# A four-layer float32 kernel: x laid out by features for the opening, rope scores by four heads, two VectorE steps moved

## The diff under test

Some inputs are rearranged on the host before the launch, into additional input tensors: x by features in four quarters, the first attention's input weight by blocks of columns, the first norm's gain and the small parameters by columns, and the spatial weights transposed. In the opening x is loaded once by features for the products, each quarter ahead of the matching quarter of the value block, and once by tokens for the residual, later. The transposes of x, the gain, the parameters and the spatial weights on TensorE go, with their copies out of PSUM. The value product goes quarter by quarter for both token tiles; the blocks after it are split in halves. In latent attention the rope scores of four heads are made together, ahead of the plain scores of their two pairs, one in each 32-row group; the rope part of the last query block is made between the first scores and the first transposes; the loop goes by two pairs. VectorE splits the second block of the feed-forward after the ab mixer in two halves inside the entry of that layer (enter_deferred); the key's rope in latent attention comes after the second latent norm.

```diff
+        x_cols = swa_pT.rearrange("p a b c -> p (a b c)")[:, 0:KT * SEQ].rearrange("p (k t c) -> p k t c", k=KT, t=NT)
...
-                sp.dma_start(ws[:], t_in["ab_ws_2"][0].rearrange("g t s -> t g s")).then_inc(S["ws_loaded"], 16)
+                sp.dma_start(wsT[:], t_in["ws_cols"]).then_inc(S["ws_loaded"], 16)
...
-            w = t_in["swa_w_in"][0]
-            for i, ch in zip((5, 4, 0, 1, 2, 3), sched["swa_in"]):
-                if ch.index == 0:
-                    for q, done in enumerate((S["head_loaded"], S["head1_loaded"], S["head2_loaded"], loaded[ch.slot])):
-                        k = slice(2 * q, 2 * q + 2)
-                        sp.dma_start(view(w_raw, ch)[:, k], cols(w, i * CW, CW)[:, k]).then_inc(done, 16)
-                    sp.dma_start(x_res[:, 1], t_in["x"][0, P:SEQ]).then_inc(S["x1_loaded"], 16)
-                    continue
+            w = t_in["swa_w_in_blocks"]
+            head = sched["swa_in"]
+            for q, done in enumerate((S["head_loaded"], S["head1_loaded"], S["head2_loaded"], loaded[head[0].slot])):
+                k = slice(2 * q, 2 * q + 2)
+                sp.dma_start(x_cols[:, k], t_in["x_quarters"][q]).then_inc(S[f"xq{q}_loaded"], 16)
+                if q:
+                    sp.dma_start(view(w_raw, head[0])[:, k], w[5][:, k]).then_inc(done, 16)
+            for half, done in enumerate((S["head3_loaded"], loaded[head[1].slot])):
+                k = slice(4 * half, 4 * half + 4)
+                sp.dma_start(view(w_raw, head[1])[:, k], w[4][:, k]).then_inc(done, 16)
+            for t, done in enumerate((S["head4_loaded"], loaded[head[2].slot])):
+                sp.dma_start(x_res[:, t], t_in["x"][0, t * P:(t + 1) * P]).then_inc(S[("x0_loaded", "x1_loaded")[t]], 16)
+                k = slice(4 * t, 4 * t + 4)
+                sp.dma_start(view(w_raw, head[2])[:, k], w[0][:, k]).then_inc(done, 16)
+            for i, ch in zip((1, 2, 3), head[3:]):
                 if ch.index == SLOTS:
                     small_inputs()
-                load(ch, cols(w, i * CW, CW))
+                load(ch, w[i])
...
+            def head_x_high(q):
+                act.wait_ge(S[f"xq{q}_loaded"], 16)
+                for k in (2 * q, 2 * q + 1):
+                    last = act.activation(xT_hi[:, :, k, :], x_cols[:, k], ACT.Copy, scale=gain_cols[:, k:k + 1])
+                last.then_inc(S["xTh_ready"], 1)
...
-            for p in range(PAIRS):
-                probabilities(p)
-                if p >= 2 and p % 2 == 0:
-                    denominators(p // 2 - 1)
-                if p >= 3 and p % 2 == 1:
-                    output_high(p // 2 - 1)
-                if p in (1, 3):
-                    high_half(o[1], p // 2)
+            probabilities(0)
+            rope_raw(1)
+            probabilities(1)
+            high_half(o[1], 0)
+            high_half(o[1], 1)
+            for n in range(1, QUADS):
+                probabilities(2 * n)
+                probabilities(2 * n + 1)
+                denominators(n - 1)
+                output_high(n - 1)
             split[0] = o[1].index + 1
...
-            def enter_deferred(use, n, then):
+            def enter_deferred(use, n, then, second=None):
+
+                def part(half):
+                    if half == 0:
+                        dve.wait_ge(S["hi_done"], second.index + 1)
+                    k = slice(4 * half, 4 * half + 4)
+                    return dve.tensor_tensor(view(w_lo, second)[:, k], view(w_raw, second)[:, k],
+                                             view(w_hi, second)[:, k].bitcast(F32), ALU.subtract)
 
                 for j in range(2):
                     add_residual(n, 0, (j,))
                     gained(n, 0, j)
+                if second:
+                    part(0)
                 transposed_low(use, 0, (0,))
                 add_residual(n, 1, (0,))
                 gained(n, 1, 0)
...
                 add_residual(n, 1, (1,))
                 gained(n, 1, 1)
                 transposed_low(use, 1)
+                if second:
+                    part(1).then_inc(S["lo_done"], 1)
+                    split[0] += 1
...
-            low_upto(o[1].index + 1 + SLOTS)
             dve.wait_ge(S["ab_r2_ready"], NT)
-            enter_deferred(3, 4, sched["ffn2a"][2].index + 1)
+            enter_deferred(3, 4, sched["ffn2a"][2].index + 1, second=sched["ffn2a"][1])
...
             latent_norm(0)
+            latent_norm(1)
             rope_key(0)
-            latent_norm(1)
             low_values(0)
...
+            maxima(1)
+            rope_cos(1)
+            transposed_p(0)
             rope_sin(1)
-            maxima(1)
-            for p in range(PAIRS):
-                if p % 2:
-                    reciprocals(p // 2)
-                transposed_p(p)
-                if p >= 2 and p % 2 == 0:
-                    output(p // 2 - 1)
-                if p + 2 < PAIRS:
-                    maxima(p + 2)
-                if p >= 3 and p % 2 == 1:
-                    output_low(p // 2 - 1)
-                if p in (2, 4):
-                    low_half(o[1], p // 2 - 1)
+            for n in range(1, QUADS):
+                reciprocals(n - 1)
+                maxima(2 * n)
+                maxima(2 * n + 1)
+                transposed_p(2 * n - 1)
+                if n < 3:
+                    low_half(o[1], n - 1)
+                output(n - 1)
+                transposed_p(2 * n)
+                output_low(n - 1)
             split[0] = o[1].index + 1
+            reciprocals(QUADS - 1)
+            transposed_p(PAIRS - 1)
...
-            def head_transposes(t):
-                pe.wait_ge(S[("x0_loaded", "x1_loaded")[t]], 16)
-                for q in range(4):
-                    if t:
-                        pe.wait_ge(*quarter("head_xl", "xTl_ready", 0, q))
-                    for i in range(2):
-                        k = 2 * q + i
-                        last = pe.transpose(quarter_bank(q)[:, i * P:(i + 1) * P], x_res[:, t, k * P:(k + 1) * P], ident[:])
-                    last.then_inc(quarter("head_t", "t_psum", t, q)[0], 1)
...
+            def head_values(q):
+                pe.wait_ge(S["xTl_ready"], q + 1)
+                if q < 3:
+                    pe.wait_ge(S["head_lo"], q + 1)
+                else:
+                    arrived(c[0])
                 hi, lo = view(w_hi, c[0]), view(w_lo, c[0])
                 for k in (2 * q, 2 * q + 1):
-                    last = product(bank[5][:, t * CW:(t + 1) * CW], xT_hi[:, t, k, :], xT_lo[:, t, k, :], hi[:, k, :], lo[:, k, :],
-                                   k == 0, k == KT - 1)
+                    for t in range(NT):
+                        last = product(bank[V_TILE[t]][:, 0:CW], xT_hi[:, t, k, :], xT_lo[:, t, k, :], hi[:, k, :], lo[:, k, :],
+                                       k == 0, k == KT - 1)
                 return last
 
-            head_transposes(0)
-            for q in range(3):
-                head_values(0, q)
-            head_transposes(1)
-            head_values(0, 3)
             for q in range(4):
-                last = head_values(1, q)
+                last = head_values(q)
             last.then_inc(S["mm_done"], 1)
             pe.wait_ge(S["head_lo"], 4)
...
-            pe.wait_ge(S["consts_ready"], 2)
-            pe.wait_ge(S["small_loaded"], 64)
-            pe.transpose(bank[0][:, 0:48], prows, ident[0:48, 0:48]).then_inc(S["params_psum"], 1)
-            pe.wait_ge(S["ws_loaded"], 32)
-            for g in range(BG):
-                last = pe.transpose(bank[3][:, g * P:(g + 1) * P], ws[:, g, :], ident[:])
-            last.then_inc(S["wsT_psum"], 1)
...
+            def ropes(n):
+                if n == 0:
+                    pe.wait_ge(S["c_krT_ready"], 1)
+                    pe.wait_ge(S["c_qn_ready"], 2)
+                else:
+                    pe.wait_ge(S["c_probs"], 8 * n)
+                if n % 2 == 0:
+                    pe.wait_ge(S["c_rope_ready"], n // 2 + 1)
+                for t in range(NT):
+                    for i in range(4):
+                        at = slice(CR * i, CR * i + CR)
+                        pe.matmul(bank[4 + i][:, t * SEQ:(t + 1) * SEQ], c_qr[at, n, t * P:(t + 1) * P], c_kr[at, :],
+                                  start=t == 0, stop=False)
+
             def scores(p):
-                if p == 0:
-                    pe.wait_ge(S["c_krT_ready"], 1)
-                    pe.wait_ge(S["c_qn_ready"], 1)
-                if p == 1:
-                    pe.wait_ge(S["c_qn_ready"], 2)
                 if p == 4:
                     pe.wait_ge(S["c_qn_ready"], 4)
-                if p in (0, 4):
-                    pe.wait_ge(S["c_rope_ready"], p // 4 + 1)
-                if p >= 2:
-                    pe.wait_ge(S["c_probs"], 4 * (p - 1))
                 for t in range(NT):
                     for e in range(2):
                         at = slice(64 * e, 64 * e + 64)
```

(146 more changed lines are left out.)

37 lines of the change are left out of this document (6 added, 31 removed).

## The program it belongs to

```python
def first_block(x, ...):
    h = rms_norm(x, norm_mix[0])
    x = x + sliding_window_sink_attention(h, swa_w_in[0], swa_sinks[0], swa_w_out[0])
    x = x + swiglu_ffn(rms_norm(x, norm_ffn[0]), ffn_w_gate_up[0], ffn_w_down[0])
    return rms_norm(x, final_norm)

def second_block(x, ...):                        # layer 0, then layer 1
    x = x + ab_mixer(rms_norm_2(x, ab_norm[0]), ...)        # mLSTM heads and spatial gating
    x = x + square(relu(rms_norm_2(x, ffn_norm[0]) @ w1[0])) @ w2[0]
    x = x + mla_mixer(rms_norm_2(x, c_norm[0]), ...)        # latent attention, 16 heads
    x = x + square(relu(rms_norm_2(x, ffn_norm[1]) @ w1[1])) @ w2[1]
    return rms_norm_2(x, final_norm)

def mla_mixer(...):            # per head: 64 plain and 32 rope features, one rope key for all heads
    s = einsum("bqhd,bkhd->bhqk", concat(q_nope, q_rope), concat(k_nope, k_rope)) * scale
    o = einsum("bhqk,bkhd->bqhd", softmax(s), v)
```

## Baseline

| | |
|---|---|
| Time, median of 3 | 866.1 us |
| Profiled execution: its own time, and its span | 865.33 us, 863.6 us |
| TensorE (PE) busy | 852.1 us, 99% of the span |
| VectorE (DVE) busy | 541.1 us, 63% |
| ScalarE (ACT) busy | 434.0 us, 50% |
| Chain of work that ended last | PE 94%, DVE 4%, ACT 1% |
| Mean granted TensorE clock | 0.998 of full speed |

### Its profile

How to read it: one execution, slowest core, us unless ns; L and a number is a source line. 1 busy time by engine, 2 the same in 40 slices (tenths; PEclk the granted TensorE clock), 3 DMA queues, 4 the chain that set the end, 5 groups by cost and what they waited for, 6 DMA issues and landing times.

```text
span 863.6 us, 14014 instructions
## 1 busy us (share of the span) xinstructions
PE 852.1 (99%) x5688; PEld 765.2 (89%) x5688; DVE 541.1 (63%) x591; ACT 434.0 (50%) x591; POOL 48.5 (6%) x117
## 2 busy tenths in 40 slices
PE   8999999999999999999999999999999999999996
PEld 8977999999998898979999999999767999999995
DVE  5897654444548688895855555567576575555553
ACT  6665533443345686645544444355565454444431
POOL 2200000000001101200000000022000000000000
PEclk9999999999999999999999999999999999999999
DMA  9644356545554673454766555434403475555501
GB/s 315 233 153 156 123 195 194 194 162 188 184 195 150 203 238 145 136 177 120 262 225 194 182 180 179 142 131 162 162 12 121 161 253 189 191 183 179 186 35 49
DMA packets 96489, 147.67 MB, mean 171 GB/s; under 512 B 4138, under 2 KB 77938, under 8 KB 96450
## 3 DMA queue, kind: packets, MB, share of 16 engines
q1 hardware_dynamic: 95186, 143.11, 50.2%
q0 software_dynamic: 1248, 4.02, 1.4%
q10 hardware_dynamic: 16, 0.00, 0.0%
HBM read 146.05 MB, written 1.05 MB: 170 GB/s over the span
## 4 chain that ended last, share of the span: by engine, by line
PE 94%; DVE 4%; ACT 1%; issue 0%; POOL 0%; DVEq 0%; POOLq 0%; ACTq 0%
PE bank L1923 28%; PE bank L1924 28%; PE bank L1925 28%; DVE w_lo L1201 1%; PE bank L1995 1%; PE bank L2590 1%; PE bank L2613 1%; PE bank L2575 1%; PE bank L2569 1%; PE bank L2124 1%; PE bank L2143 1%; PE bank L2341 0%; PE bank L2313 0%; PE bank L2047 0%; PE bank L2160 0%
## 5 line engine op out<-in xcount | busy, mean ns | idle before, releaser
L1201 DVE TENSOR_TENSOR w_lo<-w_raw,w_hi 128x2048 fp32r<-128x2048 f32 (+1 forms) x128 | 287.1, 2251 | 151.3 <-ACT w_hi L687 151.0
L1923 PE MATMUL bank<-xT_hi,w_hi 128*128 128x256 f32 x1068 | 304.1, 285 | 0.1
L1924 PE MATMUL bank<-xT_lo,w_hi 128*128 128x256 f32 x1068 | 302.1, 283 | 0.0
L1925 PE MATMUL bank<-xT_hi,w_lo 128*128 128x256 f32 x1068 | 302.1, 283 | 0.0
L687 ACT ACTIVATE w_hi<-w_raw 128x2048 fp32r<-128x2048 f32 (+3 forms) x129 | 241.4, 1878 | 89.7 <-PE bank L1925 84.7
L1923 PEld LDWEIGHTS bank<-xT_hi,w_hi 128*128 128x128 f32 x1068 | 203.9, 191 | 5.0 <-issue 2.0
L1924 PEld LDWEIGHTS bank<-xT_lo,w_hi 128*128 128x128 f32 x1068 | 204.0, 191 | 2.0 <-issue 0.2
L1925 PEld LDWEIGHTS bank<-xT_hi,w_lo 128*128 128x128 f32 x1068 | 203.9, 191 | 0.2
L1923 PE MATMUL bank<-w_hi,ff_hi 128*128 128x512 f32 x344 | 134.6, 391 | 0.0
L1924 PE MATMUL bank<-w_lo,ff_hi 128*128 128x512 f32 x344 | 134.3, 390 | 0.0
L1925 PE MATMUL bank<-w_hi,ff_lo 128*128 128x512 f32 x344 | 133.9, 389 | 0.0
(11 more groups left out here) (271 smaller groups left out, 732.8 us busy)
## 6 DMA issues: line engine op xcount, KB each, us to landing
w_raw<-in_ffn_w SPq DMA_DIRECT2D x64, 1024.0 KB, 5.3
w_raw<-in_ffn_w_gate_up SPq DMA_DIRECT2D x22, 1024.0 KB, 5.1
w_raw<-in_ab_w_in SPq DMA_DIRECT2D x12, 1024.0 KB, 6.9
w_raw<-in_ffn_w_down SPq DMA_DIRECT2D x11, 1024.0 KB, 4.9
w_raw<-in_swa_w_in SPq DMA_DIRECT2D x5, 1024.0 KB, 11.2
w_raw<-in_swa_w_out SPq DMA_DIRECT2D x4, 1024.0 KB, 6.3
w_raw<-in_ab_w_out SPq DMA_DIRECT2D x4, 1024.0 KB, 4.8
w_raw<-in_c_w_out SPq DMA_DIRECT2D x4, 1024.0 KB, 5.2
```

The source lines that it names most:

```text
L1201: dve.tensor_tensor(view(w_lo, ch), view(w_raw, ch), view(w_hi, ch).bitcast(F32), ALU.subtract).then_inc(S["lo_done"], 1)
L1923: pe.matmul(out, sh, mh, start=first, stop=False)
L1924: pe.matmul(out, sh, ml, start=False, stop=False)
L1925: return pe.matmul(out, sl, mh, start=False, stop=last)
```

## Timing with the edit

Run time stayed within half a per cent, down by 0.2%.

The changed kernel takes 864.55 us (median of 12 runs, 863.07 to 867.15) against 866.42 us for the kernel before (12 runs, 865.65 to 867.41). The ratio is 0.998, 95% interval 0.997 to 0.9989: faster, by about 1.8 us, half of the 3.7 us forecast.

The account below looks back on a forecast made before the run. TensorE was taken to bound the kernel, so only its waits or removed work pay. Opening 2.1, small transposes 0.6 and latent attention 1.0 us off 866.1 gave 862.4 us, between 859.6 and 865.6; faster 0.82, within 0.2% 0.12, slower 0.06.

Parts of the forecast that it names:

- the two parts that the forecast counted on: The opening, -2.1 us and -0.6 us, and the new order of latent attention, -1.0 us.
- Moved VectorE steps: The VectorE waits moved by the change, put at 0 in the sum.
- Latent attention: Rope products of four heads together: 4.2 us saved over eight pairs, less new waits, about 1.0 us remains.
- The saving: Latent attention's rope scores: if four row groups overlap, four heads cost what two did, 4.2 us saved over eight pairs.
- the price of the new waits: Latent attention: about 0.6 us in each of three rounds, 1.4 us at the last transposes, none to 1 us at start.
- The case feared: Four row groups overlap no better than two and queued blocks eat the opening's gain: about 868.5 us; slower 0.06.
- Opening: Start of the kernel: key product 2.1 us earlier than 15.16, and 0.6 us from five small transposes that go.
- the small transposes: Five transposes for small parameters and spatial weights, at 0.13 us each, go from TensorE: 0.6 us.
- The first term: Opening: first product near 6.3 us, value product ends near 12.1, key block split by about 13.0, 2.1 us earlier.

## Looking back

### Why the prediction was wrong: half of the gain

The change makes the kernel about 1.8 us faster, 864.55 us against 866.42 us, ratio 0.998 (0.997 to 0.9989). The forecast was 862.4 us, a gain of 3.7 us: the change is faster, as forecast, and its time lies in the forecast range of 859.6 to 865.6 us, but the gain is half of what was forecast. The main cause is that the parts pull against each other. The two moved VectorE steps alone (a weight block's subtraction in halves and the key's rope, put behind the normed x that TensorE waits for) give 864.55 us against 866.25 us beside them, ratio 0.998 (0.9971 to 0.9989): as much as the whole change. The opening adds about 1.6 us, known only by difference, and the new order of latent attention costs 0.6 us where it should have gained 1.0 us. That the time lies in the range is in part luck: the two parts that the forecast counted on give about 1.0 us together, and the steps that it put at nothing make up the rest.

- **Moved VectorE steps: put at 0, measured -1.7 us alone.** This term failed by oversight: the trace before lists TensorE waiting 0.7 us and 0.3 us for VectorE's normed x at the two places that the steps precede. In the traces the products behind them come 1.0 and 0.5 us earlier.
- **Latent attention: put at -1.0 us, measured +0.6 us alone** (ratio 1.0007, 0.9998 to 1.0016). The saving was right: the rope product of four heads holds TensorE for 1.08 us, that of two took 1.06 us, so 8 x 1.06 less 4 x 1.08 gives 4.2 us, as forecast. That four 32-row products overlap agrees with the Trainium skill's "TensorEngine Tiling (Array Packing)", section Theoretical Speedup, which gives up to four times for 32 rows. What was mis-sized is the price of the new waits, 3.2 us forecast and 5.8 us measured: 1.8 us for the outputs of three rounds were 2.2, 1.4 us for the last transposes were 1.8, nothing to 1 us at the start, taken as nothing in the sum, was 1.6, and the last denominators wait 0.2 us. Plain scores that got 0.8 us shorter were left out on the other side. The last transposes wait because two pairs' transposes now follow each other into the same two banks, and VectorE must copy the first out. With the first output block's products put back between them the kernel took 862.51 us, ratio 0.9956 (0.9943 to 0.997), and the latent stage was 1.2 us shorter than before the change. So the forecast gain of this part was there for a small change of order. That this time is close to the forecast one is chance, as the other terms of the sum came out differently. The case feared, that four row groups overlap no better than two, did not come. With latent attention put back whole the kernel took 863.3 us, ratio 0.9961 (0.9948 to 0.9975).
- **Opening: put at -2.1 us for the first product of the key block, which ends the value product, and -0.6 us for the small transposes; about -1.6 us measured, by difference** (the change without its latent part, 0.9961, less the VectorE steps alone, 0.998; known to about 1.4 us to either side, as the opening was not run by itself). The small transposes were right, a step of -0.93 us in the traces. The key product was expected at 13.0 us and came at 15.41 us, or at 14.08 us in the trace of the same opening with full clock, 1.1 us and not 2.1 us before the 15.16 us of the kernel before. The first term was too early: the first product started at 8.09 us, not 6.3, because the first quarter of the value block, on ScalarE's queue, reached ScalarE only at 6.59 us, though DMA had moved some 1.2 MB by then (217, 375, 240 and 250 GB/s from 2 to 6 us, 291 in the next) and this quarter and the first of x are 0.5 MB. Three other traces with the same queues have the first product at 7.49 to 7.92 us. Issued in order on SyncE's queue the quarter came at 5.43 us and the first product at 6.92 us, but the key product only at 14.20 us at full clock. So an earlier first quarter did not bring the later ones earlier. Why DMA was slower in the first microseconds than in the kernel before stays open.
- **A term that was missing: the clock.** TensorE waited 2.0 us for that quarter, and its granted clock then was 0.50, the 1.2 GHz level, from 9 to 12 us. In two traces of this opening with full clock the value product took 5.97 us (with five more warm-up products and no wait) and 6.54 us (behind a wait of 0.92 us) instead of 7.32. The same happened behind the 1.8 us wait at the end of latent attention. The Trainium skill's "TensorE: Matmul & The Clock Gate", Part 1: The HAM clock gate, says that half rate is the state of an idle engine, and that one kernel's number of slow products at its start differs from run to run. The runs here vary in the same way: behind the same 1.8 us wait the clock halved in two traces and stayed full in two others, and the changed kernel's 12 runs spread from 863.07 us at a mean clock of 0.999 to 867.15 us at 0.992. Idleness does not fit every stretch: near 337 us the clock halved with no listed wait ahead. The kernel before pays for its clock too, so this term explains little of the missing gain: at a mean clock of 0.998 or more the change gains 2.4 us instead of 1.8, an estimate from few runs.

The intervals are about 0.8 us to either side, and wider for the opening, so the parts (-1.7, -1.6, +0.6) need not sum to the measured -1.8 us. The runs at a mean clock of 0.998 or more, few of each, come closer: about -1.5 us for the steps, -1.2 us for the opening by difference and +0.5 us for latent attention, -2.2 us in all, against the 2.4 us above. How often each stretch halves was not measured, and the half clock near 337 us, in two of the seven traces beside that of the kernel before, stays open.

### What to carry to other kernels

Where TensorE is busy 99% of the span, look first at the short list of its waits: two of under 1 us, removed by moving work of VectorE behind what TensorE waits for, gave by themselves as much as the whole change with its rewritten opening and attention loop. When products are regrouped to share the array, count the PSUM banks on the way out as well, and keep independent products between two transposes into the same bank. Waits of 1.5 to 2 us were followed here, in some executions, by products at half clock that cost about 0.8 to 1.6 us more, so a wait removed can be worth more than its own length. Runs of one kernel are best compared together with their mean clock.

### What was not expected of the hardware

The granted clock halved behind waits of only 1.47, 1.82, 1.97 and 2.00 us, and not every time: behind 1.53 us in the opening of the kernel before, and behind 1.8 us in two traces, it stayed full. A stretch cost about 0.8 to 1.6 us, and PE read as fully busy in it. From 12 to 16 us DMA moved 410 to 426 GB/s in the changed kernel, which loads blocks that lie in one piece for each partition, against 345 to 393 GB/s in the kernel before. From 2 to 7 us, where the opening needed it, it moved 217 to 375 GB/s against 271 to 389. Neither was tried by itself.
